# Later loads of three quarters of the output weights, and finer waits before the down projection, in a hybrid decoder layer on eight cores

## The edit

In the planner, quarter 1 of the output weights (and so 2 and 3, which follow it) also waits for the load of the last block of sample state-space states, and each quarter's transfer is given 20 us in place of 11. GpSimd waits for that load ahead of issuing quarter 1. In the down projection, TensorE waited for the last piece of the group's hidden product ahead of the first tile; it now waits for piece 0 ahead of tile 0, piece 1 ahead of tile 4 and piece 2 ahead of tile 8.

```diff
     w = [(V, ('sf5', 1))] + [('dma', ('sts', h), 1.0) for h in (5, 6, 7)]
     for q in range(4):
-        p.add(L, ('wo', q), 1.2, r + 50, w if q == 0 else [(L, ('wo', q - 1))])
-        p.add('dma', ('wo', q), 11.0, r + 50, [(L, ('wo', q), 1.0)])
+        p.add(L, ('wo', q), 1.2, r + 50, w if q == 0 else [(L, ('wo', q - 1))] + ([('dma', ('hnl', 7), 1.0)] if q == 1 else []))
+        p.add('dma', ('wo', q), 20.0, r + 50, [(L, ('wo', q), 1.0)])
...
             pe.wait_ge(*C.at('wd', gi))
-            pe.wait_ge(*C.at('up_', b0 + nb - 1, 2))
             for ot in range(9):
+                if ot in (0, 4, 8):
+                    pe.wait_ge(*C.at('up_', b0 + nb - 1, ot // 4))
                 for dq in range(4):
                     b = bank(PS8, 'down', gi, ot, dq)
                     for j in range(nb):
...
                 for h in (5, 6, 7):
                     pool.wait_ge(*C.at('gst_s', h))
+            elif q4 == 1:
+                pool.wait_ge(*C.at('hn_in', 7))
             pool.dma_start(v3(WO[q4], 16), w_out_v[:, :, q4 * 512:(q4 + 1) * 512]).then_inc(
                 C.inc('wo%d' % q4, 'wo', q4, by=16), 16)
```

## The program it belongs to

```python
D_MODEL = 2048; BATCH = 4; SEQ = 2048; DEC_BATCH = 128; DEC_SEQ = 8; D_FF = 5632
...
def hybrid_layer(x, gdn_conv, gdn_S, ssm_conv, ssm_h, p):
    h = rmsnorm(x, p['attn_norm_w'])
    proj = h @ p['w_in']
    qkv_raw, z_g, b_raw, a_raw, z_s, xbc_raw, dt_raw = jnp.split(proj, offs, axis=-1)
...
    o, gdn_S_new = gated_delta_chunked(q, k, v, g, beta, gdn_S)
...
    y, ssm_h_new = ssd_chunked(xs, dt, A, Bh, Ch, ssm_h)
...
    mix = jnp.concatenate([o, y], axis=-1)
    x = x + mix @ p['w_out']
    h2 = rmsnorm(x, p['ffn_norm_w'])
    ff = jax.nn.silu(h2 @ p['w_gate']) * (h2 @ p['w_up'])
    x = x + ff @ p['w_down']
    return x, (gdn_conv_new, gdn_S_new, ssm_conv_new, ssm_h_new)
```

## Baseline

| what | us |
| --- | --- |
| median of three runs | 2886.36 |
| the profiled execution, its time | 2875.44 |
| span of its slowest core | 2873.7 |
| spans of the eight cores | 2830.3 to 2873.7 |
| PE busy | 2600.3 (90%) |
| DVE busy | 1481.9 (52%) |
| ACT busy | 923.1 (32%) |
| POOL busy | 329.1 (11%) |

### Profiler output for the unedited kernel

One profiled execution on the slowest core, in us unless ns is written; L12 is line 12 of the kernel. 1 busy time (PEld: TensorE's weight loads), 2 busy tenths in 40 slices (PEclk: granted clock), 3 DMA queues, 4 the chain that ended last, 5 costly groups with the idle time before them and its releaser, 6 DMA issues.

```text
span 2873.7 us, 57811 instructions; the slowest of 8 cores (2830.3 to 2873.7 us)
## 1 busy us (share of the span) xinstructions
PE 2600.3 (90%) x18963; PEld 1734.2 (60%) x18963; DVE 1481.9 (52%) x3262; ACT 923.1 (32%) x2489; POOL 329.1 (11%) x278
## 2 busy tenths in 40 slices
PE   5799998989999899999779399999999999999997
PEld 4577776777778777777657345544544454445543
DVE  5767766676766567768554223344224422443235
ACT  5735554555556355544321101200000000000004
POOL 3000100100000011201122000101110111101102
PEclk9999998999999999999687789999999999999999
DMA  9634343343253457553576944756854676357643
GB/s 226 136 77 60 73 69 58 64 86 64 56 79 66 55 57 72 55 66 51 127 207 179 200 109 92 107 51 75 88 65 39 74 88 74 35 69 88 74 45 132
DMA packets 517420, 250.47 MB, mean 87 GB/s; under 512 B 364649, under 2 KB 488453, under 8 KB 513418
## 3 DMA queue, kind: packets, MB, share of 16 engines
q0 software_dynamic: 307152, 105.00, 33.9%
q1 hardware_dynamic: 209838, 140.73, 20.1%
q10 hardware_dynamic: 144, 1.05, 0.1%
HBM read 302.02 MB, written 49.71 MB: 122 GB/s over the span
## 4 chain that ended last, share of the span: by engine, by line
PE 77%; DVE 7%; DMA 6%; issue 4%; ACT 4%; SPq 1%; POOL 0%; DVEq 0%; ACTq 0%; POOLq 0%
PE pb L1791 12%; PE pb L1787 12%; PE pb L1799 12%; PE pb L1351 11%; PE pb L1766 4%; PE pb L1303 4%; PE pb L1385 4%; PE pb L1293 3%; PE pb L1287 2%; DMA hn<-st_s 1%; DVE tmb L2341 1%; SPq L3149 1%; PE pb L1517 1%; PE pb L1510 1%; PE pb L1623 1%
## 5 line engine op out<-in xcount | busy, mean ns | idle before, releaser
L1351 PE MATMUL pb<-hT,w 128*128 128x348 bf16 (+1 forms) x2976 | 514.8, 319 | 20.9 <-DVE K L2344 10.7
L1351 PEld LDWEIGHTS pb<-hT,w 128*128 128x128 bf16 x2976 | 290.5, 100 | 161.9 <-issue 26.7
L2341 DVE TENSOR_TENSOR fft<-sil,pb 128x512 bf16<-128x512 f32 x132 | 73.2, 555 | 605.5 <-PE pb L1791 605.5
L2315 ACT ACTIVATE sil<-pb 128x512 f32<-128x512 f32 x132 | 64.8, 491 | 937.0 <-PE pb L1787 937.0
L1791 PE MATMUL pb<-h2t,wu 128*128 128x512 bf16 (+1 forms) x2112 | 364.7, 326 | 0.0
L1787 PE MATMUL pb<-h2t,wg 128*128 128x512 bf16 (+1 forms) x2112 | 364.7, 326 | 0.0
L1799 PE MATMUL pb<-wd,fft 128*128 128x512 bf16 x1584 | 344.0, 379 | 7.8 <-DVE fft L2341 7.1
L2341 DVE TENSOR_TENSOR x<-x,pb 128x512 f32<-128x512 f32 x396 | 269.7, 687 | 79.3 <-PE pb L1799 79.0
L1787 PEld LDWEIGHTS pb<-h2t,wg 128*128 128x128 bf16 x2112 | 179.4, 98 | 168.2
L1791 PEld LDWEIGHTS pb<-h2t,wu 128*128 128x128 bf16 x2112 | 178.9, 98 | 166.1
L1799 PEld LDWEIGHTS pb<-wd,fft 128*128 128x128 bf16 x1584 | 154.1, 98 | 194.2 <-issue 10.3
(11 more groups left out here) (391 smaller groups left out, 3851.6 us busy)
## 6 DMA issues: line engine op xcount, KB each, us to landing
w<-w_in POOLq DMA_DIRECT2D x52, 512.0 KB, 7.4
wg<-w_gate POOLq DMA_DIRECT2D x44, 512.0 KB, 7.2
wu<-w_up POOLq DMA_DIRECT2D x44, 512.0 KB, 10.5
wd<-w_down POOLq DMA_DIRECT2D x11, 2048.0 KB, 19.7
xs<-xin SPq DMA_DIRECT2D x17, 1024.0 KB, 6.0
xs<-xin SPq DMA_DIRECT2D x36, 256.0 KB, 2.9
y<-yb SPq DMA_DIRECT2D x9, 1024.0 KB, 4.0
gbc<-GRd SPq DMA_DIRECT2D x32, 256.0 KB, 3.8
```

The costliest lines, as they stand in the source:

```text
L1351: ins = pe.matmul(b[:, 0:n + 4], W3[:, kc, :], hT3[:, kc, t0:t0 + n + 4], start=(kc == 0), stop=(kc == 15))
L2315: done(act.activation(SIL[c % 2][:, 0:n], PS8.of('gate', fb, ci)[:, 0:n], AF.Silu), 'gate', fb, ci)
L2341: done(dve.tensor_tensor(out, a, b, op), *what)
```

## Forecast, written ahead of the run

TensorE was taken to set the pace, except for a 43.4 us hole waiting for block 7. Savings of 20 + 7 = 27 us gave 2886 - 27 = 2859 us, range 2836 to 2880.

## On the chip

The edit saved 0.52% of the run time.

The changed kernel took 2861.9 us (median), the kernel before, timed anew beside it, 2874.04 us. The ratio is 0.9948, 95% interval 0.9928 to 0.9968: about 15 us less (9 to 21), where 27 were forecast. Medians are over all executions, while ratios, and the means of timed executions given further down, leave out those in which one die of the chip ran longer at a lower clock, which happens with every kernel here; so a ratio and the medians beside it can differ a little.

The account below looks back on a forecast made before the run.

Parts of the forecast that it names:

- the load of the last states is held up by the weights: Block 7's 40.3 us load shares the transfer engines with output weights; without them it lands after about 20 us, saving 20.
- The forecast's 20 us: Block 7's load: 40.3 us moved about 8 MB at 202 GB/s, 4 MB of it weights; without them, about 20 us.
- nothing of the weights would compete with the load: From 1611 us on, during block 7's load, no output weights would be in transfer beside it.
- the store ahead of it stays as slow as it was: The store of block 4, whose buffer block 7 uses, stays at 21.9 us because quarter 0 is not moved.
- the later quarters cost the output projection little: At the output projection, quarters 1 and 2 land before they are wanted, 28 and 62 us on; little comes back.
- the finer waits of the down projection are worth 7 us: The down projection's wait moves to a piece long done; nearly all of 7.1 us in 11 groups goes.
- the sum is these two terms: Whole kernel: 20 us off the hole plus 7 us off the down projection's waits, 27 us in all.
- strongest way to the other side: The newly computed order of all engines could delay sample work or the activations' load: 2900 us; slower by over 2%, 0.02.

Follow-up runs that it names:

- the old order: The full change with the planner's figure for the weights' transfer left at 11 us, against the kernel before: 2853.07 us, ratio 0.987; rerun 2842.49 us, ratio 0.988.

## Afterwards

### Why the prediction was right in its range and wrong in its sum

The main cause of the measured outcome: later weights and finer waits gave about 27 us by the stages of the traces, and the order of the first part, computed anew because the planner's figure for the weights' transfer went from 11 to 20 us, took about 20 us of it, both as means of the eight cores. The ratio of 0.9948 is about 15 us less, where 27 were forecast. With that one figure left at 11 us the change took the kernel from 2877.49 to 2842.49 us (ratio 0.988, 0.9849 to 0.991), beside 2863.21 us with it at 20 on the same chip. With that figure alone changed the kernel became slower, by a ratio of 1.0056 (1.003 to 1.0081).

That the changed kernel took 2861.9 us, 3 us from the forecast of 2859, is luck. The forecast was counted down from 2886.36 us, and the same kernel timed anew took 2874.04. The range of 2836 to 2880 us allowed any gain from 6 to 50 us, so it says little that the time fell into it.

- **That the load of the last states is held up by the weights, and that this is worth 20 us: right in cause and size, but two terms behind the size were off and cancelled.** TensorE's wait for the last block of sample states fell from 35.6 to 16.3 us on the mean of eight cores (43.4 to 17.9 on core 1). With the planner's figure alone changed, and so the weights as early as before, it stayed at 37.3 us. The load of the block went from 40.3 to 21.8 us on core 1. While it ran in the kernel before (1611 to 1651.3 us), the queue of the weights (q0) and the other queue (q1) shared the transfer engines; the columns are packets, MB and share of the 16 engines' time:

```profile
DMA packets 7518, 8.24 MB, mean 204 GB/s; under 512 B 72, under 2 KB 6044, under 8 KB 7518
...
q0 software_dynamic: 3767, 3.83, 65.7%
q1 hardware_dynamic: 3751, 4.41, 43.3%
```

  The Trainium skill, "DMA: Bandwidth & Descriptors", section "Queues, rings and completion order", says that each engine takes turns between the queues that have work, a packet at a time. The trace agrees: 3767 and 3751 packets in the same 40 us, and in each stretch of 4 us from 1597 to 1649 us the two counts are within 3% of each other. What such a turn costs can be read too: from 1629 to 1633 us, 508 packets of the weights (0.50 MB) took 84.3% of the engines' time and 509 of the other queue (0.26 MB) 31.5%.

  The forecast's 20 us were 4 MB, what is left of 8 MB without two quarters of weights, at the old 202 GB/s. The split was read rightly (4.41 and 3.83 MB). But the step that nothing of the weights would compete with the load failed: the first quarter was still under way, with 1.16 MB beside it, and the other queue moved 4.77 MB. And the rate did not stay at 202 GB/s. The kernel after (1618.5 to 1640.4 us), and below it the same waits with the planner's figure at 11, where the first quarter had landed before the load (1589 to 1605.2 us, load 16.1 us):

```profile
DMA packets 6199, 5.93 MB, mean 271 GB/s; under 512 B 72, under 2 KB 4889, under 8 KB 6199
...
q1 hardware_dynamic: 5052, 4.77, 75.1%
q0 software_dynamic: 1147, 1.16, 32.9%
```

```profile
DMA packets 4322, 4.42 MB, mean 273 GB/s; under 512 B 48, under 2 KB 3004, under 8 KB 4322
...
q1 hardware_dynamic: 4322, 4.42, 101.0%
```

  More bytes than forecast at a higher rate gave nearly the forecast time. That the rate is lower beside the weights because one of their packets takes longer is read from these figures and was not tested by a run.

- **That the store ahead of it stays as slow as it was: off in size.** It took 14.5 us after and 21.9 before on core 1, but 16.1 and 18.3 us in two other executions with the later weights. What remains of the wait, some 16 us, is mostly the load of the block itself, which took 16.1 us with no weights beside it.

- **That the later quarters cost the output projection little: right.** The quarters start only when the last block of states has landed. From the output projection's start to the down projection's it is 208.5 us before and 208.6 after, and TensorE's waits on core 1 after hold none for a quarter.

- **That the finer waits of the down projection are worth 7 us: right, a little more.** The idle time ahead of it fell from 7.8 to 0.7 us, and the part lasts 966.7 us and not 974.8, 8.1 us less. Alone, this change gave a ratio of 0.9958 (0.9909 to 1.0008), which its time can't settle by itself.

- **That the sum is these two terms: wrong, and this step failed.** The prediction named a newly computed order as its strongest way to the other side and yet put it at zero in the sum. It was +20.0 us: the last dense tile of the first part (the last gate tile of the input projection, L1385) started at 1371.0 us and not at 1351.0 on the mean of the cores. The two terms themselves came to 27.4 us in the stages of the traces (19.3 and 8.1). The planner's own forecast had the direction of the missing one. Its modelled end of the last gate tile, of the sample steps and of the weights' fourth quarter, in us, with what was measured for the last dense tile:

| planner's figure | last gate tile | sample steps | fourth quarter lands | measured last dense tile, mean of cores |
| --- | --- | --- | --- | --- |
| 11 | 1282.5 | 1525.5 | 1556.4 | 1350.7, 1348.8 (later weights), 1351.0 (before) |
| 15 | 1282.9 | 1522.5 | 1569.4 | 1362.7 |
| 20 | 1293.1 | 1529.7 | 1596.6 | 1371.0, 1372.5 (later weights), 1377.7 (old waits) |

  Of the orders it tries, the planner keeps the one whose last step ends first. With each of the three figures that last step is the fourth quarter of the weights, so an order that lets the dense tiles end 10.6 us later could still be its choice. With a figure of 15 us, a third order, the full change took 0.986 of the kernel before (0.9797 to 0.9923), which doesn't tell it from the old order (0.987 beside it). The measured delay at 20 us, 20.0 us, is about twice the modelled one; where the planner's model and the chip part was not tested. That it chose by the weights' end is read from its code and these figures, not shown by a run.

- **What PE waited for in the new order.** Idle time ahead of the dense groups went from 26.7 to 43.3 us on core 1, mostly for VectorE's steps on the convolution's outputs. On the slowest core of its own profiled execution each, it was 40.8 + 9.7 = 50.5 us with the figure alone changed, and 20.3 + 1.3 = 21.6 us with the change's waits and the figure left at 11. No single step holds it: a small matmul that comes once in each dense block (L1365) stands in core 1's timeline at 356.6, 365.8 and 370.2 us before and 358.9, 371.7 and 381.7 after, then at 585.7, 589.5 and 634.5 against 592.8, 595.3 and 633.6, and near the end at 1243.9 and 1260.9 against 1264.5 and 1278.2. The lag comes, shrinks and comes again. Which step of the order starts it stays open.

The slowest core gains more than the mean of the cores, and this is why the waits gave 35 us in time and 27 by the stages. Over the timed executions on one chip:

| spans, mean over the timed executions, us | mean of the eight cores | slowest core | from the mean to the slowest |
| --- | --- | --- | --- |
| before | 2855.8 | 2875.1 | 19.2 |
| the change's waits, figure left at 11 | 2827.3 | 2839.8 | 12.5 |
| full change, figure at 20 | 2849.6 | 2863.1 | 13.5 |

The waits took 28.5 us off the mean of the cores, close to the 27 forecast, and 35.3 off the slowest core, as the cores also became more alike. The order took 22.3 us back on the mean and 23.3 on the slowest. In the two ratios of the full change, 0.9948 and 0.9964, some 10 to 15 us of gain are left.

### What to carry to other kernels

Where a program computes the order of the work from a table of durations, a new figure in the table is a change of its own: compare the lists of every engine with those of before, and time the figure alone. Here the waits in the old order gave 1.2%, and one figure took more than half of it back. A load that the critical path waits for should be costed by the bytes that are queued beside it, and the bulk transfer nobody needs yet put behind it. Ask also whether the rate stays the same without those bytes: here it went from 204 to 271 GB/s.

### What the runs showed of the hardware

The cores suffered unequally from the same collision. The wait for the last block of sample states was 27.0 to 43.4 us over the eight cores with all weights under way, and 15.2 to 17.9 us with only the first quarter, so with the collision taken away the wait was also more alike on the cores.

After the wait, TensorE's work runs at a lower clock for a while: the granted clock is 0.57 in the 26 us behind it and 0.98 in the stretch that follows. The stretches behind the wait (columns: PE, PEld, DVE, ACT and POOL busy with counts, granted clock, DMA share, GB/s) and rows of PE's timeline ahead of it and behind, in the kernel after:

```profile
1640.00:1666.00 26.00, 19.74 (x79) 15.20 (x80) 7.86 (x21) 4.55 (x10) 3.43 (x3) 0.57 1.00 145
1666.00:1802.00 136.00, 136.00 (x671) 67.34 (x670) 46.83 (x67) 20.01 (x32) 3.43 (x3) 0.98 0.54 108
...
1618.17 1.10 PE L1709 MATMUL pb<-bz,sxw 128*128 128x512 f32 x2
...
1641.52 1.91 PE L1709 MATMUL pb<-bz,sxw 128*128 128x512 f32 x2
```

The same pair of matmuls takes 1.10 us before the wait, where the granted clock is 1.00 (2.4 GHz), and 1.91 behind it, where it is 0.50 (1.2 GHz) from 1640 to 1650 us. The shorter wait, 17.9 us and not 43.4, didn't spare TensorE that: the pair took 1.91 us behind the long wait of the kernel before as well. From the end of the wait to the output projection it is 25.7 us after and 22.4 before on core 1, but 21.4 and 22.2 on the mean of the cores, so the change neither won nor lost by it.
